# Loading the second x chunk ahead of the modulation weights, with the weights in quarters, in an eight-core transformer block on Trainium2

## The edit

Chunk 1 of x and the first key block are queued ahead of the modulation weights. The weights come in quarters of 2 MB, each with the shift and the scale of two slices; VectorE alone sums them, 512 columns at a time, with the running sum in the PSUM bank `po` and the last of eight sums written to `k_t`. Chunks 0 and 1 are worked together: each quarter is followed by its two tiles of chunk 0 and its two of chunk 1, the logits of chunk 1 follow after the pair, and the near bias (`near_bias`) is computed at that point. VectorE now takes the low part of the first two tiles, the high part of the last two of the pair and of all later tiles. Statistics of chunk 2 follow the last sum.

```diff
+PIECES = 4
+PK = KT // PIECES
...
-            w_ada_sb = early.enter_context(nc.sbuf_tensor("w_ada_sb", [P, 2, KT, 2, CH], F32))
+            w_ada_sb = early.enter_context(nc.sbuf_tensor("w_ada_sb", [P, PIECES, KT, CH], F32))
...
         def norm_on_dve(ch, j):
-            return j < (TPC // 2 if ch < 2 else 1)
+            return j < (TPC // 2 if ch % 2 == 0 and ch + 1 < NC else 1)
...
-        shift_row, scale_sum, both_sum = k_t[0:1, 0:CH], k_t[:, CH:2 * CH], k_t[:, 2 * CH:4 * CH]
+        def piece_sum(q):
+            return k_t[:, q * CH:(q + 1) * CH]
+
+        tile_at = [(ch, k) for q in range(PIECES) for ch in range(2) for k in range(q * PK, (q + 1) * PK)]
+        tile_at += [(ch, k) for ch in range(2, NC) for k in range(KT)]
+        IN_PIECE, PAIRED = 2 * PK, 2 * KT
 
 
...
         def lo_on_dve(t):
 
-            ch, k = divmod(t, KT)
-            return ch == 0 and k < KT // 2
+            return t < 2
 
         def hi_on_dve(t):
 
-            ch, k = divmod(t, KT)
-            return ch > 0
+            return t >= PAIRED - 2
 
         def h_top(t):
...
-            def load_ada(half):
+            def load_ada(q):
                 for k in range(KT):
-                    sp.dma_start(w_ada_sb[:, half, k], w_ada[half, k]).then_inc(ada_in[half * KT + k], 16)
-
+                    sp.dma_start(w_ada_sb[:, q, k], w_ada[q, k]).then_inc(ada_in[q * KT + k], 16)
+
+            load_x(1)
+            load_block(0)
             load_ada(0)
-            load_block(0)
             sp.dma_start(early_sb[:, :], early_cols).then_inc(early_in, 16)
-            load_ada(1)
-            load_x(1)
+            for q in range(1, PIECES):
+                load_ada(q)
             load_x(2)
-
             sp.dma_start(sel_sb[:, :, :], selectors.rearrange("b (a n) -> b a n", a=NEAR // SEL)).then_inc(sel_in, 16)
             sp.wait_ge(rel_zero, 1)
...
             load_block(1)
 
-            sp.wait_ge(ada_rows, 1)
-            sp.wait_ge(ada_acc, 2 * KT)
+            sp.wait_ge(ada_acc, PIECES * KT)
             load_x(3)
...
                 pool.tensor_tensor(h_lo[at], modulated[t % 4], h_hi[at].bitcast(F32), ALU.subtract).then_inc(h_ready_p, 1)
 
+            split_lo(0)
             pool.wait_ge(early_in, 16)
             pool.wait_ge(bf_step, 1)
             pool.tensor_copy(bf_w[:, :, 0:B_HEADS], bf_raw).then_inc(bf_step, 1)
             pool.wait_ge(bf_step, 2)
             pool.tensor_tensor(bf_w[:, :, LO_AT:BF_COLS], bf_raw, bf_w[:, :, 0:B_HEADS].bitcast(F32), ALU.subtract).then_inc(bf_ready, 1)
-
-            split_lo(0)
...
             inverse_deviation(0)
             normalize(0, range(TPC))
-            act.wait_ge(ada_rows, 1)
-            act.activation(shift_row, misc[0][0:1, :], ACT.Copy).then_inc(ada_copied, 1)
+            inverse_deviation(1)
             split_hi(0)
-            act.wait_ge(mod_ready, 2)
-            for t in range(NC * KT):
-                ch, k = divmod(t, KT)
-                if t == KT // 2:
-                    act.wait_ge(lam_ready, 2)
-                    act.activation(lam_sum[:, :], lam_sum[:, :], ACT.Exp).then_inc(lam_ready, 1)
-                    act.wait_ge(mod_ready, 4)
+            normalize(1, range(TPC))
+            for t in range(PAIRED):
+                if t % IN_PIECE == 0:
+                    act.wait_ge(mod_ready, 2 * (t // IN_PIECE + 1))
                 modulate(t)
                 if not hi_on_dve(t):
                     top(t)
-                if ch == 0 and k == KT - 2:
-                    inverse_deviation(1)
-                if ch == 0 and k == KT - 1:
-                    normalize(1, range(TPC))
-                if ch and k == 2:
+            inverse_deviation(2)
+            normalize(2, range(TPC))
+            take_k(0, 0)
+            take_z(0)
+            for t in range(PAIRED, NC * KT):
+                ch, k = tile_at[t]
+                modulate(t)
+                if k == 2:
                     if ch + 1 < NC:
                         inverse_deviation(ch + 1)
                     take_k(0, ch - 1)
                     take_z(ch - 1)
-                if ch and ch + 1 < NC and 3 <= k < 2 + TPC:
+                if ch + 1 < NC and 3 <= k < 2 + TPC:
                     normalize(ch + 1, range(k - 2, k - 1))
-                if ch == NC - 2 and k == KT - 1:
+                if ch + 1 < NC and k == KT - 2:
+                    act.wait_ge(lam_ready, 2)
+                    act.activation(lam_sum[:, :], lam_sum[:, :], ACT.Exp).then_inc(lam_ready, 1)
+                if ch + 1 < NC and k == KT - 1:
                     split_hi(1)
             take_k(0, NC - 1)
...
-            def sum_scale(n):
-
-                half, k = divmod(n, KT)
+            def sum_piece(n):
+
+                q, k = divmod(n, KT)
                 dve.wait_ge(ada_in[n], 16)
-                total = both_sum if half else scale_sum
-                src = w_ada_sb[:, 1, k].rearrange("p s n -> p (s n)") if half else w_ada_sb[:, 0, k, 1, :]
-                if k:
+                src, running = w_ada_sb[:, q, k], po[:, :]
+                if n:
                     dve.wait_ge(ada_acc, n)
-                    ins = dve.scalar_tensor_tensor(total, src, silu_c[:, k:k + 1], total, ALU.mult, ALU.add)
+                if k == 0:
+                    ins = dve.tensor_scalar(running, src, silu_c[:, k:k + 1], None, ALU.mult)
                 else:
-                    ins = dve.tensor_scalar(total, src, silu_c[:, k:k + 1], None, ALU.mult)
+                    total = piece_sum(q) if k == KT - 1 else running
+                    ins = dve.scalar_tensor_tensor(total, src, silu_c[:, k:k + 1], running, ALU.mult, ALU.add)
                 ins.then_inc(ada_acc, 1)
 
-            def modulation(half):
-
-                dve.wait_ge(ada_cols, half + 1)
-                at = slice(half * KT // 2, (half + 1) * KT // 2)
-                low, high = (slice(s * KT + half * KT // 2, s * KT + (half + 1) * KT // 2) for s in range(2))
-                dve.tensor_tensor(shift[:, at], po[:, low], ada_bias[:, low], ALU.add).then_inc(mod_ready, 1)
-                dve.scalar_tensor_tensor(scale1[:, at], po[:, high], 1.0, ada_bias[:, high], ALU.add, ALU.add).then_inc(mod_ready, 1)
+            def modulation(q):
+
+                dve.wait_ge(ada_cols, q + 1)
+                at = slice(q * PK, (q + 1) * PK)
+                low, high = (misc[1][:, (2 * q + i) * PK:(2 * q + i + 1) * PK] for i in range(2))
+                dve.tensor_tensor(shift[:, at], low, ada_bias[:, q * PK:(q + 1) * PK], ALU.add).then_inc(mod_ready, 1)
+                dve.scalar_tensor_tensor(scale1[:, at], high, 1.0, ada_bias[:, KT + q * PK:KT + (q + 1) * PK], ALU.add, ALU.add).then_inc(mod_ready, 1)
...
 
 
+            for ch in range(2):
+                for n in range(2 * TPC):
+                    half_stats(ch, n)
+                statistics(ch)
+                if ch:
+                    for n in range(2):
+                        sum_piece(n)
+                deviation(ch)
+                normalize(ch)
+            for n in range(2, KT):
+                sum_piece(n)
+            modulation(0)
+            sum_piece(KT)
+            for t in range(2):
+                split_h(t)
+            for q in range(1, PIECES):
+                for n in range(q * KT + (q == 1), (q + 1) * KT):
+                    sum_piece(n)
+                modulation(q)
             for n in range(2 * TPC):
-                half_stats(0, n)
-            statistics(0)
-            deviation(0)
-            normalize(0)
-            for n in range(KT):
-                sum_scale(n)
-            modulation(0)
-            for k in range(KT // 2):
-                sum_scale(KT + 2 * k)
-                sum_scale(KT + 2 * k + 1)
-                split_h(k)
-                if k == 0:
-                    lambda_products()
-            lambdas()
-            half_stats(1, 0)
-            half_stats(1, 1)
-            modulation(1)
-            for n in range(2, 2 * TPC):
-                half_stats(1, n)
-            statistics(1)
-            deviation(1)
-            normalize(1)
+                half_stats(2, n)
+            for t in range(PAIRED - 2, PAIRED):
+                split_h(t)
+            statistics(2)
+            deviation(2)
+            normalize(2)
             for n in range(TPC):
-                half_stats(2, n)
+                half_stats(3, n)
...
-            for ch in range(1, NC):
-                for k in range(KT):
-                    split_h(ch * KT + k)
-                    if ch + 1 < NC:
-                        if k < 2:
-                            half_stats(ch + 1, TPC + 2 * k)
-                            half_stats(ch + 1, TPC + 2 * k + 1)
-                        if k == 1:
-                            statistics(ch + 1)
-                        if k == 2:
-                            deviation(ch + 1)
-                            normalize(ch + 1)
-                    if ch + 2 < NC and k >= 4:
```

(180 more changed lines are left out.)

2 lines of the change are left out of this document (removed).

## What the kernel has to compute

```python
def reference(x, c, w_in, w_out, rel_bias, lam_q1, ..., w_ada, b_ada, ln_g, ln_b):
    # SEQ 2048, D_MODEL 1024
    ada = jax.nn.silu(c) @ w_ada[layer] + b_ada[layer]
    shift, scale, gate = jnp.split(ada, 3, axis=-1)
    h = _layernorm(x) * (1.0 + scale[:, None]) + shift[:, None]
    proj = h @ w_in[layer]
    aq, ak, av, ag, bq, bk, bv, bg, bf = jnp.split(proj, offsets, axis=-1)
    ya = _diff_attention(aq, ak, av, rel_bias, lam, lam_init, diff_norm_g[layer])   # 4 heads
    log_f = jax.nn.log_sigmoid(bf + b_forget[layer])
    yb = _forgetting_attention(bq, bk, bv, log_f)                                   # 8 heads
    y = jnp.concatenate([ya * jax.nn.silu(ag), yb * jax.nn.silu(bg)], axis=-1) @ w_out[layer]
    x = _layernorm_affine(DEEPNORM_ALPHA * x + gate[:, None] * y, ln_g[layer], ln_b[layer])
```

## Where the time went without the edit

| What | Value |
|---|---|
| Time, median of 3 runs | 656.55 us |
| The profiled execution's own time | 663.15 us |
| Its span, slowest core (core 1) | 661.4 us, granted clock 0.958 |
| Its span, core 5 | 652.7 us, granted clock 0.981 |
| TensorE busy, core 5, 0 to 30 us | 11.88 us, granted clock 1.00 |
| 30 to 60 us | 18.84 us, granted clock 0.68 |
| 60 to 110 us | 48.74 us, granted clock 0.99 |
| 110 us to the end | 530.79 of 543 us, granted clock 1.00 |
| VectorE busy, core 5, 30 to 60 us | 26.31 us |
| DMA, core 5, 0 to 30 and 30 to 60 us | 279 and 315 GB/s |

### One profiled run, no edit

One profiled execution on the slowest core, in us unless ns is written; L12 is line 12 of the kernel. 1 busy time (PEld: TensorE's weight loads), 2 busy tenths in 40 slices (PEclk: granted clock), 3 DMA queues, 4 the chain that ended last, 5 costly groups with the idle time before them and its releaser, 6 DMA issues.

```text
span 661.4 us, 9221 instructions; the slowest of 8 cores (652.7 to 661.4 us)
## 1 busy us (share of the span) xinstructions
PE 621.1 (94%) x3248; PEld 498.2 (75%) x3248; DVE 409.4 (62%) x958; ACT 251.7 (38%) x579; POOL 186.7 (28%) x202
## 2 busy tenths in 40 slices
PE   0777999999999999999999999999999999999994
PEld 0255767888778887888788878887888788878783
DVE  4688964569567865776568766615641564154857
ACT  1435774360145114421442155314531453057600
POOL 0114674061015301440126002600270027015800
PEclk9986999999999899999999999999989998999897
DMA  7998002020201202030203020102010202007601
GB/s 240 333 331 259 1 1 64 1 73 8 62 18 55 58 22 74 23 90 17 80 17 96 17 64 1 64 1 63 1 65 1 63 1 65 1 32 196 187 1 63
DMA packets 20270, 46.54 MB, mean 70 GB/s; under 512 B 1920, under 2 KB 6272, under 8 KB 20224
## 3 DMA queue, kind: packets, MB, share of 16 engines
q1 hardware_dynamic: 20224, 45.95, 22.9%
HBM read 44.90 MB, written 1.05 MB: 69 GB/s over the span
## 4 chain that ended last, share of the span: by engine, by line
PE 85%; DVE 6%; DMA 3%; ACT 2%; issue 2%; SPq 1%; POOL 0%; DVEq 0%; ACTq 0%
PE proj L1423 20%; PE proj L1425 19%; PE proj L1424 19%; PE st L1493 9%; DMA w_ada_sb<-in_w_ada 3%; PE po L1537 3%; PE po L1531 3%; PE misc L1516 2%; DVE k_t L971 1%; PE po L1509 1%; DVE h_hi L929 1%; PE st L1353 1%; SPq L512 1%; DVE stats L897 1%; PE misc L1544 1%
## 5 line engine op out<-in xcount | busy, mean ns | idle before, releaser
L1423 PE MATMUL proj<-h_hi,w_hi 128*128 128x512 f32 (+1 forms) x608 | 269.0, 442 | 0.0
L1425 PE MATMUL proj<-h_hi,w_lo 128*128 128x512 f32 (+1 forms) x608 | 227.8, 375 | 0.0
L1424 PE MATMUL proj<-h_lo,w_hi 128*128 128x512 f32 (+1 forms) x608 | 227.8, 375 | 0.0
L1423 PEld LDWEIGHTS proj<-h_hi,w_hi 128*128 128x128 f32 x608 | 117.2, 193 | 22.6 <-issue 8.7
L1424 PEld LDWEIGHTS proj<-h_lo,w_hi 128*128 128x128 f32 x608 | 117.4, 193 | 21.4 <-issue 7.5
L1425 PEld LDWEIGHTS proj<-h_hi,w_lo 128*128 128x128 f32 x608 | 116.7, 192 | 20.7
L595 POOL TENSOR_TENSOR w_lo<-w_raw,w_hi 128x512 fp32r<-128x512 f32 x32 | 40.5, 1286 | 258.8 <-ACT w_hi L672 258.8
L633 POOL TENSOR_TENSOR acc_den<-scores,acc_den 128x448 f32<-128x448 f32 (+6 forms) x104 | 81.9, 787 | 15.2 <-POOL acc_den L633 0.4
L1493 PE MATMUL st<-q_pad,k_t 128*128 128x512 f32 (+15 forms) x256 | 81.3, 399 | 2.0 <-ACT scores L734 1.4
L696 ACT ACTIVATE k_t<-proj 128x512 f32<-128x512 f32 x32 | 19.1, 597 | 147.3 <-PE proj L1425 143.9
L743 ACT ACTIVATE scores<-scores 128x512 f32<-128x512 f32 (+15 forms) x128 | 44.7, 421 | 41.0 <-DVE scores L1131 40.0
(11 more groups left out here) (204 smaller groups left out, 767.0 us busy)
## 6 DMA issues: line engine op xcount, KB each, us to landing
w_raw<-in_w_blocks SPq DMA_DIRECT2D x32, 512.0 KB, 4.4
w_ada_sb<-in_w_ada SPq DMA_DIRECT2D x16, 512.0 KB, 16.7
early_hi<-in_x SPq DMA_DIRECT2D x8, 512.0 KB, 12.9
y_t<-in_w_gate SPq DMA_DIRECT2D x16, 256.0 KB, 3.1
late_lo<-in_x SPq DMA_DIRECT2D x4, 512.0 KB, 11.2
late_hi<-in_w_out SPq DMA_DIRECT2D x4, 512.0 KB, 7.6
late_lo<-in_w_out SPq DMA_DIRECT2D x4, 512.0 KB, 6.7
y_t<-in_x SPq DMA_DIRECT2D x2, 512.0 KB, 18.5
```

Source lines behind the costliest of these rows:

```text
L1423: pe.matmul(out_ap, w_hi[:, hi_slot(b), k, :], hi, start=(k == 0), stop=False)
L1424: pe.matmul(out_ap, w_hi[:, hi_slot(b), k, :], lo, start=False, stop=False)
L1425: ins = pe.matmul(out_ap, w_lo[:, b % 3, k, :], hi, start=False, stop=(k == KT - 1))
```

## On the chip

Run time stayed within half a per cent, up by 0.46%.

The changed kernel takes 660.1 us (median of 14 runs), the kernel before on the same chips 656.6 us: ratio 1.0046, 95% interval 1.0035 to 1.0057. The prediction was 653.4 us with a range up to 658.0. The profiled execution took 660.15 us, its slowest core's span is 658.3 us, core 5's is 654.0 us. The first score product starts at 109.11 us on core 5 before and at 110.90 us after; over the eight cores the mean goes from 109.6 to 112.0 us. What stands behind the scores is as long as it was (543.6 and 543.1 us on core 5). So nearly all of the loss lies ahead of about 111 us.

What follows compares the result with a forecast made beforehand. Up to about 108 us TensorE was taken as fed, not full; chunk 2 starting 1.8 us earlier plus 1.9 us of near bias gave about 3.5 us, less a little for slow clock: 653.4 us, range 648.5 to 658 us.

Steps and rivals of the forecast that it cites:

- The wait for chunk 1 goes and VectorE sets the end of the paired stage: Paired stage: the wait for x chunk 1 disappears; all modulation sums fall to VectorE, which was expected to set its end.
- The last modulation: Paired stage on VectorE: 32 sums at about 0.80 us (25.6 us), plus other work, put it near 60.6 us.
- the other terms: Besides the sums: chunk 1's statistics 4.9 us, aggregate and normalization about 3, column turns and low splits 9.7.
- Chunk 2's first tile: After the last modulation: statistics 4.9, high splits 1.6, preparation chain about 9 us; tile at 76.1 us, 1.8 us earlier.
- slow clock at the restart: When TensorE restarts on chunk 2, a slow clock takes back a little of the total gain of about 3.5 us.
- From there on TensorE's pace: After chunk 2's first tile: TensorE sets the pace, one tile in 1.60 us, with later stages untouched.
- The near bias leaves the stretch: Behind the start of chunk 2: the near bias, 1.9 us of TensorE, no longer stands there and is gained.
- The other side: Strongest way to a slower kernel: PSUM sums near 0.95 us each, adding 5 us, ending at 658 us; slower: chance 0.19.

## Looking back

### Why the kernel became slower and not faster

**The main cause.** In both kernels the fourth tile of x chunk 2 is the last thing that TensorE waits for before the scores: 0.23 us before and 0.57 us after, on core 5. That tile's high part stands far back in VectorE's queue, and the change put more into that queue. The modulation sums were 16.1 us of VectorE's time (in the first half TensorE summed the shift columns) and are now 24.0 us: 32 operations of 0.75 us. Against these 8 us, six high parts that moved to ScalarE (4.8 us) and two low parts (1.4 us) went out. On core 5 VectorE is busy 61.15 us up to that fourth high part in the kernel before and 62.76 us in the changed one, and idle 21.5 and 21.7 us; the tile's product starts at 84.90 us before and 86.70 us after, the scores at 109.11 and 110.90 us.

That the sums weigh on the time is shown. With 12 of the 32 left out and all loads kept, the ratio to the kernel before fell from 1.0046 to 0.9947. With the columns of the third and fourth quarter turned two tiles sooner in both kernels, the same 12 sums, 10.3 us of VectorE, make the whole difference between ratios of 1.0014 and 0.9899, 7.5 us. Part of such a gain comes through TensorE's clock, and no run separates it: between 40 and 50 us it was 0.70 to 0.85 in the changed kernel and 1.00 with the 12 sums left out. The balance itself, 8.0 us in and 6.2 us out, is read from the traces; no run gives the shift columns back to TensorE or the high parts back to VectorE.

**Step by step.**

- *The wait for chunk 1 goes and VectorE sets the end of the paired stage.* The second half is right: behind chunk 1's statistics no wait on VectorE up to the last modulation is put down to a load. The first half counted on a wait that was not one for a load. In the kernel before VectorE never stood for chunk 1, on any core; it came to it at 43.55 us (core 5), behind its sums, and TensorE's 4.34 us of waiting before 56.31 us were for pieces that VectorE normalized late. So an earlier load alone could not shorten it. On core 5 VectorE's waits for loads did fall, from 8.7 to 4.3 us (those for weights went), and its waits for columns, into which TensorE turns each finished sum, rose from 4.35 to 6.65 us.
- *The last modulation, the moment at which shift and scale of the fourth quarter of the weights are ready, at 60.6 us.* It came at 62.2 us on core 5 and at 62.8 to 65.7 us on the others. One sum costs 0.86 us from start to start, not 0.80: 32 x 0.06 us make 1.9 us, and the other terms nearly cancel. A wait was mis-sized as well: the columns of the third quarter stand in TensorE's queue behind three tiles of the second, and where TensorE had the lower clock there, VectorE stood 2.2 us (core 5) to 3.4 us (core 3). Two limits of nearly the same length lie side by side: 8 x 0.86 + 1.25 = 8.1 us of VectorE, and 8.15 us from one modulation through ScalarE, GpSimd and three tiles on TensorE to the next columns. With the sums shortened alone a quarter stayed at 8.1 us, with the columns moved two tiles forward alone at 8.1 to 8.4 us (ratio 1.0014), with both it fell to 5.4 and 6.3 us and the ratio to 0.9899.
- *Chunk 2's first tile 15.5 us behind the last modulation, at 76.1 us.* It came 18.9 us behind it on core 5, at 81.1 us. The prediction's sum had no term for the near bias (1.9 us) and the logits of chunk 1 (3.75 us), which stand ahead of that tile in TensorE's queue: the pair ended only at 71.6 us, and the near bias, twelve transposes and the logits then filled TensorE up to 81.1 us with 0.6 us of idle time. On five of the eight cores, core 5 among them, the granted clock fell to about half there and the transposes took 2.79 us instead of 1.50; the three cores at full clock had the tile after 17.5 us. This is the slow clock at the restart that the prediction allowed for. With 12 of the 16 products of the logits left out the tile came after 15.5 us.
- *From there on TensorE's pace, 1.60 us a tile.* This is the step that failed outright. Chunk 2's fourth tile waits for VectorE, which has to take chunk 3's statistics and deviation between chunk 2's high parts; the sum gave that work no time on the path. The fourth tile starts 23.5 us behind the last modulation on the cores at full clock and 24.5 us on core 5, where the sum had 15.5 + 3 x 1.6 = 20.3 us. On core 1 VectorE is busy for 20.06 of the 21.26 us from the last modulation to that tile's high part. With chunk 1's logits left out the first tile came 15.5 us behind the last modulation, just as forecast, and the fourth still 23.5 us behind it (ratio 1.0039). Leaving out chunk 3's statistics as well brought the fourth tile to 21.5 us and the ratio to 1.0002. It did not bring 20.3 us, since VectorE then stood 2.72 us for ScalarE's first modulated tile of chunk 2: ScalarE is a limit close behind.
- *The near bias leaves the stretch: 1.9 us gained.* Nothing was gained. The kernel before has it between chunk 2's second and third tile, where TensorE would have had to wait for VectorE's fourth high part (82.66 us) in any case; with the near bias in between it still waited 0.23 us for the low part made from it (TensorE, core 5, kernel before):

```profile
80.73 1.85 PE L1396 MATMUL po<-rel_diag,sel_sb 128*128 128x16 f32 x16
...
84.90 0.50 PE L1456 MATMUL proj<-h_hi,w_hi 128*128 128x512 f32 x1 [0.23 <-POOL h_lo L602]
```

- *The other side: sums in PSUM at 0.95 us each, 658 us.* The direction came true, the reason only in part: a sum took 0.86 us from start to start, which makes 1.9 us and not 5, and an operation in PSUM lasts as long as one in SBUF, 755 against 751 ns. PSUM was the better place by far: with the running sums in SBUF the kernel took 666.1 us, ratio 1.0134, since each of GpSimd's low parts that met a sum doubled it. That the measured time lies near these 658 us is luck.

**The size.** On core 5 the sum missed the fourth tile by 86.7 - 80.9 = 5.8 us: 1.6 at the last modulation and 4.2 behind it, of which 3.2 are VectorE's queue and 1.0 the lower clock. The scores start 1.8 us later on core 5, 2.4 us later on average and 2.7 us later on the cores 4 to 7 (109.5 and 112.2 us); the time rose by 0.46%, 3.0 us. The remaining few tenths are not explained; the trace is one execution, and the spans of its cores lie between 654.0 and 658.3 us.

### What to carry to other kernels

When a change moves work between engines, add up the queue of the engine that feeds the bottleneck as far as the last point at which the bottleneck waits for it, not only to the end of the stage that was changed. A product that answers one engine (here the columns for VectorE) has a place in the other's queue: what stands ahead of it can be a limit of its own, and when two limits are equally long, an experiment that lifts one shows less than it is worth, so lift both. A load that lands early helps only if the engine that uses it was waiting for the load; look for that wait before reordering. And compare cores at the same granted clock: here a lower clock on five of eight cores was worth 1.0 us, as much as one of the experiments seemed to gain. Work moved off the bottleneck gains only where the bottleneck wasn't waiting anyway.

### What the runs showed of the hardware

- A VectorE operation with two SBUF inputs of 512 columns took 1.59 us instead of 0.76 when it met a GpSimd operation, which itself took 1.7 us instead of 1.3; with its running operand in PSUM it stayed at 0.755 us beside the same GpSimd work.
- The same meeting stretches tiny operations: chunk 3's `newton` step on 4 columns, both inputs in SBUF, took 1.20 us at 81.93 us, while GpSimd's low part ran from 81.82 to 83.11 us; alone such a step took 0.16 us. It lies on the chain to the fourth tile.
- TensorE's granted clock fell towards its lower level, 1.2 GHz, in the paired stage: on core 3 of the changed kernel TensorE stood 2.19 us before 45.07 us, and between 45 and 50 us the clock was 0.55. With the sums shortened it stayed at 1.00 from 30 to 70 us on all eight cores, and the spans of the cores lay within 1.0 us of each other instead of 4.3.
- The same waits did not bring the same clock. Behind the pair TensorE stood 1.2, 0.3 and 0.6 us on all eight cores; on three the clock stayed at 1.00 and twelve transposes took 1.50 us, on five it fell to about half and they took 2.79 us.
